# Low weight halves written over the raw weights of a four-slot ring, and eight places for the high halves

## The chip, the cores and the metric

The kernel runs on one core of a Trainium2 chip. Its time is the device time of one execution in microseconds (us). Three executions of the kernel before took 1191.81, 1192.47 and 1195.05 us; their median, 1192.47 us, is the time before. A difference of about 0.3% (3.6 us) is the least that a measurement of this kernel tells from none.

## What is computed

Two transformer blocks run one after the other on 256 tokens of width 1024, all in float32. The first has two layers (`first_block`), each a mixer and a squared-ReLU MLP with a layer norm behind each:

```python
for layer in range(DEPTH):
    ...
    h = layer_norm(DEEPNORM_ALPHA * h + mix, ln1_g[layer], ln1_b[layer])
    h = layer_norm(DEEPNORM_ALPHA * h + squared_relu_mlp(h, w_up[layer], w_down[layer]),
                   ln2_g[layer], ln2_b[layer])
```

`mix` is differential attention in layer 0 and attention over one key block of 256 in layer 1. Each MLP has 4096 hidden features. The second block (`second_block`) is a token mixer, which multiplies its input by one wide matrix `w_in` (queries, keys, values and a gate for retention, low-rank latents for a latent attention, two merge gates), and then a mixture of 32 experts of which each token takes two.

## The kernel before

**Weights as two halves.** Most products are formed three times in a reduced float32 type: a weight w is split into a high part (w rounded to that type) and a low part (w minus the high part), the input likewise, and `product` adds high x high, high x low and low x high in PSUM (lines 678 to 680; in the MLPs' first matrix `pairs_out` does the same with two matmuls, lines 807, 808 and 810).

**Blocks and halves.** The split weights and three plain ones come in 139 blocks of 1 MB or somewhat less, in one fixed order, and each split block has two halves of 128 x 1024. Block numbers set everything: 0 to 15 are attention of layer 0 (12 to 15 its output matrix), 16 to 47 the MLP of layer 0 (one block of `w_up`, one of `w_down` in turn), 48 to 63 attention of layer 1, 64 to 95 its MLP, 96 to 99 the latent columns of the mixer's matrix (`B_C`, 704 columns a half), 100 and 101 its first query and key columns (`B_RQK`), 102 to 104 a plain matrix `w_uq` that isn't split (`B_UQ`), 105 to 110 the remaining query and key columns, 111 to 138 the rest of the mixer. Here "block 105" and the like always mean these numbers; `half_index` numbers the halves of split blocks and skips 102 to 104.

**The path of one block.** `load` (line 377, on SP's queue) brings block b into slot b mod 4 of `ring`. ACT copies each half into one of the four places of `w_hi` (`high_part`, line 1507). DVE subtracts that from the raw half into one of the four places of `w_lo` (`low_part`, line 2000). PE multiplies with both. Three semaphores tie this together: `hi_ready` counts ACT's halves, `lo_ready` DVE's, `half_used` the halves that PE has done with. The waits of the kernel before:

```python
sp.wait_ge(S["lo_ready"], half_index(old, 1) + 1)      # load of block old + 4
act.wait_ge(S["half_used"], x - HIGHS + 1)             # HIGHS = 4
dve.wait_ge(S["half_used"], x - LOWS + 1)              # LOWS = 4
```

So a slot is free for the next load as soon as DVE has split its block, which is before PE multiplies with it; ACT and DVE may be four halves (two blocks) ahead of PE.

**The order of the work** is written out by hand for each engine, and each engine executes its own list in order. In an MLP, ACT's list for step v is: copy a part of the up product of step v once PE has finished it (line 1670), split the next block of `w_up`, ReLU, square and round the hidden values (lines 1674, 1676, 1680), split the block of `w_down`. DVE's list has the sums, the low parts, and two steps of a side computation `ada`, whose 512 KB loads come over POOL's queue. 

**The mixer's beginning.** PE multiplies with blocks 96 to 99 (`tile_first_out`), then with 100 and 101 (`rqk`, from `features_out`), then transposes the normalised latents (line 640, into `tp`), and then forms the queries of the latent attention with the plain blocks 102 to 104 (line 1102). Line 1102 waits for the latents' copies out of PSUM by ACT (`copied`, line 1450), for the rotation of block 101's product by DVE (`rotate`, lines 2336 to 2339), and for all pieces of blocks 102 to 104. SP's list there is: blocks 100, 101, then for each of 102, 103, 104 one load of 512 KB (line 377) and two loads of 128 KB in pieces of 32 elements (line 430), then block 105, then 106 to 110. ACT's list there is: split 97 to 101 (`high(B_C + 1, n=5)`), copy the latents out of PSUM once PE has used block 99 (lines 1739 to 1742), a root (line 1747), split block 105 (`high(rqk_block(2))`), and only then the copies of line 1450. DVE's list is alike: statistics of the latents, rotation of block 100's product, low part of 105, rotation of block 101's product.

The functions that the change touches, and what calls them, as the profile numbers them:

Of the kernel before, what the change touches and what calls it, by code (L numbers as in the profile page):

```python
# [13 lines left out]
PAIRS = D_FF // 256  # L14
RING = 4
HALF = 1024
HIGHS = 4
RUN = 32
GROUPS = 128 // RUN
COPIES = GROUPS + RUN - 1  # L20
LOWS = 4
EXPERTS = 32
SLOTS = 32
ROUNDS = SEQ // SLOTS
# [33 lines left out]
B_ATT = [0, 48]  # L58
B_MLP = [16, 64]
B_C = 96  # L60
B_RQK = 100
B_UQ = 102
# [25 lines left out]
def is_split(b):  # L88

    return b < B_UQ or B_UQ + 3 <= b < B_MOE  # L90


def slot_of(b):
    return b % RING


def split_index(b):
    return b if b < B_UQ else b - 3


def half_index(b, k):

    return 2 * split_index(b) + k


def rqk_block(i):

    return B_RQK + i if i < 2 else B_UQ + 1 + i


def whole_index(b):
    return b - B_UQ


def program(nc, A):
    f32, i32, f32r = mybir.dt.float32, mybir.dt.int32, mybir.dt.float32r
    ALU, ACT, AX = mybir.AluOpType, mybir.ActivationFunctionType, mybir.AxisListType
    ctx = ExitStack()
    with ctx:
        def sb(name, shape, dt=f32):  # L120
            return ctx.enter_context(nc.sbuf_tensor(name, shape, dt))
# [7 lines left out]
        consts = sb("consts", [128, CONST_COLS])  # L129
        with nc.sbuf_tensor("exp_ring", [128, 8, 2048], f32) as exp_ring:  # L130
            w1_slots = exp_ring
        ring = sb("ring", [128, RING, 2048])
        w_hi = sb("w_hi", [128, HIGHS, HALF], f32r)
        w_lo = sb("w_lo", [128, LOWS, HALF], f32r)
        h_tm = sb("h_tm", [128, QT, D])
        with nc.sbuf_tensor("u_rows", [128, QT, D], f32) as u_rows:
            u_tm = u_rows
# [191 lines left out]

            return w[:, cols].rearrange("(k p) n -> p k n", p=128)  # L330

        def raw_half(b, k):

            s = ring[:, slot_of(b), :]
            if B_C <= b < B_RQK:
                return s[:, 704 * k:704 * k + 704]
            if is_cols(b):
                return s.rearrange("p (k n) -> p k n", k=8)[:, :, 128 * k:128 * k + 128]
            return s[:, HALF * k:HALF * k + HALF]

        def is_cols(b):

            for a in B_ATT:
                if a + 4 <= b < a + 12:
                    return True
            for a in B_MLP:
                if b == a or (a < b < a + 31 and (b - a) % 2 == 1):
                    return True
            return B_RQK <= b < B_RV

        def high_half(b, k):

            return w_hi[:, half_index(b, k) % HIGHS, :]

        def low_half(b, k):

            return w_lo[:, half_index(b, k) % LOWS, :]

        def shaped(dst, raw):

            if len(raw.shape) == 3:
                return dst.rearrange("p (k n) -> p k n", k=raw.shape[1])
            return dst[:, 0:raw.shape[1]]
# [3 lines left out]
        def _(sp):  # L367
            def load(b, src, at=0):
                n = src.shape[1] * src.shape[2]
                if b >= RING:  # L370
                    old = b - RING
                    if is_split(old):
                        sp.wait_ge(S["lo_ready"], half_index(old, 1) + 1)
                    else:
                        sp.wait_ge(S["w_used"], whole_index(old) + 1)
                dst = ring[:, slot_of(b), 0:n].rearrange("p (k n) -> p k n", k=src.shape[1])
                sp.dma_start(dst, src).then_inc(w_full[slot_of(b)], 16)
# [6 lines left out]
            for layer in range(2):  # L384
                b = B_ATT[layer]
# [4 lines left out]
                for i in range(4):  # L390
                    load(b + i, w_row_tiles(wv, 2 * i, cols(cv, D)))
                for i in range(4):
                    load(b + 4 + 2 * i, w_cols(wq, cols(cq + 256 * i, 256)))
                    load(b + 5 + 2 * i, w_cols(wk, cols(ck + 256 * i, 256)))
# [3 lines left out]
                b = B_MLP[layer]  # L398
# [21 lines left out]
            def load_rqk(i):  # L420
                load(rqk_block(i), w_cols(w_in, cols(1024 * (i % 2) + 256 * (i // 2), 256)))
# [40 lines left out]
            for b, w, c in ((B_RV, w_in, 2048), (B_RG, w_in, 3072), (B_GR, w_in, 4800), (B_GM, w_in, 5824),  # L462
                            (B_RO, A["w_ret_o_2"][0, :, :], 0), (B_MO, A["w_mla_o_2"][0, :, :], 0)):
                for i in range(4):
                    half, k = divmod(i, 2)
# [63 lines left out]
            for q, half, done, count in ((0, 1, "out_ready", 1), (0, 0, "out_ready", 2), (1, 0, "out_scaled", 1),  # L529
                                         (1, 1, "out_ready", 3)):  # L530
                cols = slice(512 * half, 512 * half + 512)
# [91 lines left out]
        def _(pe):  # L623
# [63 lines left out]
                return x_hi[:, kt, cols], x_lo[:, kt, cols]  # L687

            def w_parts(b, k, cols):
                return high_half(b, k)[:, cols], low_half(b, k)[:, cols]  # L690

            def arrive(b):
                pe.wait_ge(w_full[slot_of(b)], 16 * (b // RING + 1))
# [1 line left out]
            def tokens_out(b, freed=None, by_tile=False, before=lambda i, j: None, cuts=(0, 512, 1024)):  # L695

                def part(i, j, q):
                    k, half = divmod(j, 2)
                    kt = 2 * i + k
                    n = cuts[half + 1] - cuts[half]  # L700
                    return product(acc[:, 2 * q + half, 0:n], x_parts(kt, slice(q * 128, (q + 1) * 128)),
                                   w_parts(b + i, k, slice(cuts[half], cuts[half + 1])),
                                   start=(kt == 0), stop=(kt == 7))
# [24 lines left out]
            def tile_first_out(b, turn, filler, cuts=(0, 512, 1024)):  # L728

                def part(i, j, q):  # L730
                    k, half = divmod(j, 2)
                    kt = 2 * i + k
                    n = cuts[half + 1] - cuts[half]
                    return product(acc[:, 2 * q + half, 0:n], x_parts(kt, slice(q * 128, (q + 1) * 128)),
                                   w_parts(b + i, k, slice(cuts[half], cuts[half + 1])),
                                   start=(kt == 0), stop=(kt == 7))
# [27 lines left out]
            def halves_out(b, x, freed=None, before=lambda i, k: None):  # L764

                for i in range(4):
                    half = i // 2
                    if freed and i % 2 == 0:
                        pe.wait_ge(S[freed], 2 * (half + 1))
                    for k in range(2):  # L770
                        before(i, k)
                        half_ready(b + i, k)
                        for e in range(2):
                            kt = 4 * (i % 2) + 2 * k + e
                            for q in range(QT):
                                tok = slice(q * 128, (q + 1) * 128)
                                last = product(acc[:, 2 * q + half, :], (x[0][:, kt, tok], x[1][:, kt, tok]),
                                               w_parts(b + i, k, slice(512 * e, 512 * e + 512)),
                                               start=(kt == 0), stop=(kt == 7))
                        last.then_inc(S["half_used"], 1)  # L780
# [289 lines left out]
            def rqk(i, between=lambda: None):  # L1070

                if i >= 2:
                    pe.wait_ge(S["rk_done" if i % 2 else "rq_done"], i // 2)
                features_out(rqk_block(i), pp[:, i % 2, :], before=lambda j: between() if j == 2 else None)
# [122 lines left out]
            for h in range(4):  # L1197
                pe.wait_ge(S["st_ready"], h + 1)
                bank = ret_bank[h]
                cols = slice(256 * h, 256 * h + 256)  # L1200
# [232 lines left out]
        def _(act):  # L1433
# [65 lines left out]
            def high_part(b, k):  # L1499

                if k == 0:
                    act.wait_ge(w_full[slot_of(b)], 16 * (b // RING + 1))
                x = half_index(b, k)
                if x >= HIGHS:
                    act.wait_ge(S["half_used"], x - HIGHS + 1)
                raw = raw_half(b, k)
                act.activation(shaped(high_half(b, k), raw), raw, ACT.Copy).then_inc(S["hi_ready"], 1)  # L1507

            def high(b, n=1):

                for bb in range(b, b + n):
                    for k in range(2):
                        high_part(bb, k)
# [8 lines left out]

            to_input_plain(count=2)
            high_part(B_ATT[0], 0)
            to_input_plain(count=2)
            high_part(B_ATT[0], 1)
            act.wait_ge(S["bias_mm"], 1)
            act.activation(bias_rows, pp[0:16, 0, :], ACT.Copy).then_inc(S["bias_copied"], 1)
# [217 lines left out]
            act.wait_ge(S["lat_stat"], 1)  # L1746
            act.activation(rstd[:, 0:4], sr[:, 0:4], ACT.Sqrt).then_inc(S["lat_rstd"], 1)
            high(rqk_block(2))
            for q in range(QT):
                tok = slice(q * 128, (q + 1) * 128)  # L1750
# [188 lines left out]
        def _(dve):  # L1939
# [53 lines left out]
            def low_part(b, k):  # L1993

                x = half_index(b, k)
                dve.wait_ge(S["hi_ready"], x + 1)
                if x >= LOWS:
                    dve.wait_ge(S["half_used"], x - LOWS + 1)
                raw = raw_half(b, k)
                dve.tensor_tensor(shaped(low_half(b, k), raw), raw, shaped(high_half(b, k), raw),  # L2000
                                  ALU.subtract).then_inc(S["lo_ready"], 1)

            def low(b, n=1):

                for bb in range(b, b + n):
                    for k in range(2):
                        low_part(bb, k)
# [279 lines left out]
            b = B_MLP[1] + 31  # L2287
# [160 lines left out]
            for q in range(QT):  # L2448
                for h in range(4):
                    j = 4 * q + h  # L2450
                    cols = slice(256 * h, 256 * h + 256)
# [327 lines left out]
```

## Time and profile before

| | |
|---|---|
| median of three executions | 1192.47 us (1191.81 to 1195.05) |
| the profiled execution | 1190.7 us, span 1188.9 us |
| PE (matmuls) busy | 1118.6 us, 94% of the span |
| PE (weight loads) busy | 898.8 us, 76% |
| DVE busy | 699.5 us, 59% |
| ACT busy | 556.3 us, 47% |
| POOL busy | 52.4 us, 4% |
| data moved | 285.17 MB, mean 240 GB/s |
| mean granted clock of TensorE | 0.974 of full speed |

The span is the time from the first to the last instruction of the profiled execution; 1.8 us lie outside it. "Busy" of an engine is the time in which at least one of its instructions ran. Matmuls are pipelined, so PE's busy time hides small losses, and the distance from one matmul's start to the next tells its pace. DMA figures are of the 16 DMA engines together.

### The profile page before, as it was taken

The page shows a single profiled execution, that of the slowest core. Times are in us where ns is not written, and L with a number is a line of the kernel's source. Part 1 is how long each engine was busy: PE and PEld are TensorE (multiplying, and loading weights), DVE is VectorE, ACT ScalarE, POOL GpSimd, SP SyncE. Part 2 cuts the span into 40 slices and gives each one's busy share as a digit, 9 for nine tenths or more (in the row PEclk, how much of TensorE's full clock was granted, in tenths as well). Part 3 has the DMA queues.
Part 4 walks back from the last instruction along what each step waited for, and adds up shares of the span by engine and source line. Part 5 has one row for each costly group of instructions (what it writes and reads, how often), then busy time and mean ns, then how long its engine had stood idle before and what let it go on. Part 6 is the DMA issues. An engine that isn't in the chain of part 4 may idle for free. (4 is left out here: it accounts for less than half of the span.)

```text
span 1188.9 us, 17973 instructions
## 1 busy us (share of the span) xinstructions
PE 1118.6 (94%) x7231; PEld 898.8 (76%) x7231; DVE 699.5 (59%) x1041; ACT 556.3 (47%) x953; POOL 52.4 (4%) x94
## 2 busy tenths in 40 slices
PE   7998899999999999999998999999999999889676
PEld 5987688888789987888887878988887866546333
DVE  3487867778766667778778626745456643312112
ACT  4567556556545646555655424345543322213112
POOL 5000000010000000010000000000000000000000
PEclk9999999999999999999998999999999989979988
DMA  9943378888755333888873652455647799999995
GB/s 273 290 168 104 107 224 295 292 280 292 244 163 191 108 117 130 321 293 275 285 262 100 137 177 72 142 206 180 209 139 262 280 374 369 389 398 386 417 416 225
DMA packets 126510, 285.17 MB, mean 240 GB/s; under 512 B 12222, under 2 KB 72891, under 8 KB 118369
## 3 DMA queue, kind: packets, MB, share of 16 engines
q1 hardware_dynamic: 116512, 249.29, 59.9%
q0 software_dynamic: 9920, 34.80, 9.1%
q8 instruction: 54, 0.88, 0.3%
q14 instruction: 24, 0.19, 0.0%
HBM read 281.87 MB, written 2.20 MB: 239 GB/s over the span
## 5 line engine op out<-in xcount | busy, mean ns | idle before, releaser
L2000 DVE TENSOR_TENSOR w_lo<-ring,w_hi 128x1024 fp32r<-128x1024 f32 (+1 forms) x272 | 320.3, 1212 | 101.1 <-ACT w_hi L1507 91.7
L1507 ACT ACTIVATE w_hi<-ring 128x1024 fp32r<-128x1024 f32 (+1 forms) x272 | 277.0, 1047 | 102.8 <-PE acc L680 77.2
L678 PE MATMUL acc<-w_hi,x_two 128*128 128x512 f32 (+2 forms) x320 | 128.5, 402 | 5.3 <-DVE x_two L1985 4.1
L680 PE MATMUL acc<-w_hi,x_two 128*128 128x512 f32 (+2 forms) x320 | 123.4, 386 | 0.0
L679 PE MATMUL acc<-w_lo,x_two 128*128 128x512 f32 (+2 forms) x320 | 123.3, 385 | 0.0
L678 PE MATMUL pp<-x_two,w_hi 128*128 128x256 f32 x384 | 112.5, 293 | 0.0
L679 PE MATMUL pp<-x_two,w_hi 128*128 128x256 f32 x384 | 108.5, 283 | 0.0
L680 PE MATMUL pp<-x_two,w_lo 128*128 128x256 f32 x384 | 108.5, 283 | 0.0
L678 PE MATMUL acc<-w_hi,hid_hi 128*128 128x512 f32 x256 | 99.8, 390 | 0.0
L680 PE MATMUL acc<-w_hi,hid_lo 128*128 128x512 f32 x256 | 99.6, 389 | 0.0
L679 PE MATMUL acc<-w_lo,hid_hi 128*128 128x512 f32 x256 | 99.6, 389 | 0.0
L808 PE MATMUL pp<-x_two,w_hi 128*128 128x512 f32 x256 | 90.0, 396 | 2.0 <-DVE x_two L1985 2.0
L808 PE MATMUL tp<-x_two,w_hi 128*128 128x512 f32 x256 | 89.8, 396 | 0.0
L678 PEld LDWEIGHTS pp<-x_two,w_hi 128*128 128x128 f32 x384 | 73.4, 191 | 4.8 <-issue 4.4
L678 PEld LDWEIGHTS acc<-w_hi,x_two 128*128 128x128 f32 x320 | 60.8, 190 | 21.2 <-DVE x_two L1985 5.6
L679 PEld LDWEIGHTS pp<-x_two,w_hi 128*128 128x128 f32 x384 | 73.5, 191 | 0.3 <-issue 0.2
L680 PEld LDWEIGHTS pp<-x_two,w_lo 128*128 128x128 f32 x384 | 73.4, 191 | 0.0
L679 PEld LDWEIGHTS acc<-w_lo,x_two 128*128 128x128 f32 x320 | 60.8, 190 | 11.9 <-issue 1.4
L680 PEld LDWEIGHTS acc<-w_hi,x_two 128*128 128x128 f32 x320 | 60.5, 189 | 11.8
L807 PE MATMUL pp<-x_two,w_lo 128*128 128x256 f32 x224 | 62.5, 279 | 0.0
L807 PE MATMUL tp<-x_two,w_lo 128*128 128x256 f32 x224 | 62.5, 279 | 0.0
L2020 DVE SCALAR_TENSOR_TENSOR mod<-stage,act_c,mod 128x1024 f32<-128x1024 f32 x48 | 61.4, 1280 | 0.0
(397 smaller groups left out, 2135.4 us busy)
## 6 DMA issues: line engine op xcount, KB each, us to landing
ring<-in_w_up_dram SPq DMA_DIRECT2D x32, 1024.0 KB, 5.7
ring<-in_w_down_dram SPq DMA_DIRECT2D x32, 1024.0 KB, 6.6
exp_ring<-in_w_dram SPq DMA_DIRECT2D x32, 1024.0 KB, 11.3
stage<-in_w_ada_dram POOLq DMA_DIRECT2D x48, 512.0 KB, 6.2
ring<-in_w_in_dram SPq DMA_DIRECT2D x24, 1024.0 KB, 5.3
ring<-in_w_in_a_dram SPq DMA_DIRECT2D x12, 1024.0 KB, 14.2
mod<-in_w_dram SPq DMA_DIRECT2D x19, 512.0 KB, 12.9
ring<-in_w_kv_shared_dram SPq DMA_DIRECT2D x8, 1024.0 KB, 6.2
```

Source lines behind the costliest of these rows:

```text
L678: pe.matmul(out, lhs[0], rhs[0], start=start, stop=False)
L679: pe.matmul(out, lhs[0], rhs[1], start=False, stop=False)
L680: return pe.matmul(out, lhs[1], rhs[0], start=False, stop=stop)
L807: pe.matmul(banks[:, c, 0:SEQ], lo, x_hi[:, kt, :], start=False, stop=False)
L808: last = pe.matmul(banks[:, c, :], hi, x_two[:, :, kt, :], start=(kt == 0), stop=(kt == KT - 1))
L1507: act.activation(shaped(high_half(b, k), raw), raw, ACT.Copy).then_inc(S["hi_ready"], 1)
L2000: dve.tensor_tensor(shaped(low_half(b, k), raw), raw, shaped(high_half(b, k), raw), ALU.subtract).then_inc(S["lo_ready"], 1)
L2020: dve.scalar_tensor_tensor(part, stage[:, i % 2, :], act_c[:, k:k + 1], part, ALU.mult, ALU.add)\
```

## The change

In blocks 12 to 99 (`in_place`) the low half is written over the raw half in the ring's slot, through `ring_lo`, a second name for the ring's bytes. `w_lo` is gone, and its place in memory makes `w_hi` eight halves deep there. Before block 12 and from block 100 on, the eight places are used as four for high halves and four for low ones, as before; `high_depth` sets from which half on ACT may count eight back (from block 14) and where that ends (before block 105). A slot whose block was split in place is freed for the next load only when PE has used both its halves.

```diff
-HIGHS = 4
+HIGHS = 8
...
-LOWS = 4
...
+def in_place(b):
+
+    return B_ATT[0] + 12 <= b < B_RQK
+
+
+def high_slot(b, k):
+
+    return half_index(b, k) % (HIGHS if in_place(b) else HIGHS // 2)
+
+
+def high_depth(x):
+
+    return HIGHS if half_index(B_ATT[0] + 14, 0) <= x < half_index(B_UQ + 3, 0) else HIGHS // 2
...
+        with nc.sbuf_tensor("ring_lo", [128, RING, 2048], f32r) as ring_lo:
+            low_ring = ring_lo
         ring = sb("ring", [128, RING, 2048])
         w_hi = sb("w_hi", [128, HIGHS, HALF], f32r)
-        w_lo = sb("w_lo", [128, LOWS, HALF], f32r)
...
         def high_half(b, k):
 
-            return w_hi[:, half_index(b, k) % HIGHS, :]
+            return w_hi[:, high_slot(b, k), :]
 
         def low_half(b, k):
 
-            return w_lo[:, half_index(b, k) % LOWS, :]
+            if in_place(b):
+                return raw_half(b, k, low_ring)
+            return w_hi[:, HIGHS // 2 + high_slot(b, k), :]
...
                 if b >= RING:
                     old = b - RING
-                    if is_split(old):
+                    if in_place(old):
+                        sp.wait_ge(S["half_used"], half_index(old, 1) + 1)
+                    elif is_split(old):
                         sp.wait_ge(S["lo_ready"], half_index(old, 1) + 1)
...
-                if x >= HIGHS:
-                    act.wait_ge(S["half_used"], x - HIGHS + 1)
+                if x >= high_depth(x):
+                    act.wait_ge(S["half_used"], x - high_depth(x) + 1)
...
-                if x >= LOWS:
-                    dve.wait_ge(S["half_used"], x - LOWS + 1)
+                if x >= HIGHS // 2 and not in_place(b):
+                    dve.wait_ge(S["half_used"], x - HIGHS // 2 + 1)
```

No instruction moves on any engine: every list has the same operations in the same order, with other tiles and other waits. The place that the prediction speaks of most is SP's list from the mixer's first blocks on. Before (from the top: blocks 100 and 101, then 102, 103 and 104 with their two small loads each, and block 105; in brackets the semaphore that an issue waits for):

```order
L377 DMA ring<-in_w_in_dram 128x8x256 [waits lo_ready] x2
L377 DMA ring<-in_w_uq_dram 128x8x128 [waits lo_ready]
L430 DMA ring<-in_w_uq_dram 128x8x32 x2
L377 DMA ring<-in_w_uq_dram 128x8x128 [waits lo_ready]
L430 DMA ring<-in_w_uq_dram 128x8x32 x2
L377 DMA ring<-in_w_uq_dram 128x8x128 [waits lo_ready]
L430 DMA ring<-in_w_uq_dram 128x8x32 x2
L377 DMA ring<-in_w_in_dram 128x8x256 [waits lo_ready]
```

And with the change:

```order
L398 DMA ring<-in_w_in_dram 128x8x256 [waits half_used] x2
L398 DMA ring<-in_w_uq_dram 128x8x128 [waits half_used]
L451 DMA ring<-in_w_uq_dram 128x8x32 x2
L398 DMA ring<-in_w_uq_dram 128x8x128 [waits half_used]
L451 DMA ring<-in_w_uq_dram 128x8x32 x2
L398 DMA ring<-in_w_uq_dram 128x8x128 [waits lo_ready]
L451 DMA ring<-in_w_uq_dram 128x8x32 x2
L398 DMA ring<-in_w_in_dram 128x8x256 [waits lo_ready]
```

Blocks 100 to 103 now wait for PE's use of blocks 96 to 99, where they waited for DVE's low halves of them; 104 and 105 wait for DVE's low halves of 100 and 101 as before, behind the others in the queue.

## Rows read from the trace of the kernel before

**Rows 1.** The page, part 1: busy us (share of span) xinstructions

```profile
PE 1118.6 (94%) x7231; PEld 898.8 (76%) x7231; DVE 699.5 (59%) x1041; ACT 556.3 (47%) x953; POOL 52.4 (4%) x94
```

**Rows 2.** Busy time by stage: stretch, length, PE PEld DVE ACT POOL, clock, DMA, GB/s

```profile
99.00:144.00 45.00, 39.18 (x189) 29.01 (x189) 34.98 (x76) 27.64 (x78) 0.00 (x0) 0.96 0.33 108
144.00:321.00 177.00, 176.29 (x895) 149.77 (x896) 134.36 (x131) 101.49 (x131) 14.74 (x28) 1.00 0.81 269
...
331.00:447.00 116.00, 114.70 (x791) 102.25 (x791) 78.23 (x136) 60.53 (x127) 1.04 (x2) 1.00 0.47 153
...
458.00:632.00 174.00, 174.00 (x884) 147.75 (x883) 131.45 (x131) 98.17 (x126) 13.19 (x25) 1.00 0.81 274
```

**Rows 3.** Waits of PE, whole span: releaser, us in total, times, longest

```profile
PE acc L678 <- DVE x_two L1985: 4.1, 3, 1.7
...
PE acc L678 <- DVE w_lo L2000: 0.6, 2, 0.4
```

**Rows 4.** Waits of ACT, 99 to 663 us, same columns

```profile
ACT w_hi L1507 <- PE acc L680: 15.2, 13, 1.7
```

**Rows 5.** Timeline, one step of the first MLP: start, length, what

```profile
238.46 0.39 PE L680 MATMUL acc<-w_hi,hid_lo 128*128 128x512 f32 x1
...
248.72 2.25 ACT L1507 ACTIVATE w_hi<-ring 128x1024 fp32r<-128x1024 f32 x2
...
250.65 2.35 DVE L2000 TENSOR_TENSOR w_lo<-ring,w_hi 128x1024 fp32r<-128x1024 f32 x2
...
255.30 0.39 PE L678 MATMUL acc<-w_hi,hid_hi 128*128 128x512 f32 x1
```

**Rows 6.** DMA issues, 217 to 262 us, then 170 to 176: count, KB each, us to landing

```profile
ring<-in_w_down_dram SPq DMA_DIRECT2D x4, 1024.0 KB, 7.3
...
ring<-in_w_up_dram SPq DMA_DIRECT2D x1, 1024.0 KB, 10.2
```

**Rows 7.** Timeline of SP's queue: blocks 103, 104 (its small loads), 105 onward

```profile
656.44 1.53 SPq L377 DMA_DIRECT2D ring<-in_w_uq_dram  x1
...
661.68 2.03 SPq L430 DMA_DIRECT2D ring<-in_w_uq_dram  x2
664.55 36.68 SPq L377 DMA_DIRECT2D ring<-in_w_in_dram  x5
```

**Rows 8.** Timeline of ACT around block 105; brackets: idle before, releaser

```profile
662.20 1.06 ACT L1507 ACTIVATE w_hi<-ring 128x1024 fp32r<-128x1024 f32 x1 [0.82 <-PE acc L680]
...
671.53 2.01 ACT L1507 ACTIVATE w_hi<-ring 128x1024 fp32r<-128x1024 f32 x2 [3.25 <-DMA ring<-in_w_in_dram]
674.05 1.40 ACT L1450 ACTIVATE scr<-tp,vec 128x128 f32<-128x128 f32 x5 [0.50 <-PE tp L640]
...
677.04 0.44 ACT L1450 ACTIVATE rows<-tp 128x128 f32<-128x128 f32 x2
```

**Rows 9.** Timeline of PE at the same place

```profile
673.52 0.93 PE L640 MATMUL tp<-consts,o_tm 128*128 128x128 f32 x7
...
677.59 17.38 PE L1102 MATMUL pp<-scr,ring 128*128 128x256 f32 x72 [1.10 <-ACT rows L1450]
```

**Rows 10.** Busy time by stretch, columns as in Rows 2

```profile
655.70:659.20 3.50, 3.50 (x24) 3.50 (x23) 1.69 (x2) 1.94 (x2) 0.00 (x0) 1.00 1.21 219
659.20:662.60 3.40, 3.40 (x24) 3.40 (x24) 2.41 (x2) 1.65 (x3) 0.00 (x0) 1.00 1.17 229
662.60:666.40 3.80, 3.80 (x34) 3.80 (x33) 2.32 (x5) 2.65 (x9) 0.00 (x0) 1.00 1.15 214
666.40:670.20 3.80, 3.80 (x34) 3.80 (x33) 3.39 (x15) 0.20 (x1) 0.00 (x0) 1.00 0.86 268
...
677.59:680.84 3.25, 3.25 (x8) 2.62 (x9) 2.05 (x4) 0.00 (x0) 0.00 (x0) 0.50 0.00 0
680.84:684.00 3.16, 3.16 (x16) 2.79 (x15) 0.00 (x0) 0.60 (x1) 0.00 (x0) 1.00 0.00 0
```

**Rows 11.** Block 101's load alone, and line 430's issues: ns min/median/max

```profile
ring<-in_w_in_dram SPq DMA_DIRECT2D x1, 1024.0 KB, 5.4
...
L430 SPq DMA_DIRECT2D ring<-in_w_uq_dram x6: 659/995/2332, 653.4 to 662.4; - x6
```

More of the change, by code:

```diff
@@ L330, in w_cols, with raw_half @@
             return w[:, cols].rearrange("(k p) n -> p k n", p=128)
-        def raw_half(b, k):
-            s = ring[:, slot_of(b), :]
+        def raw_half(b, k, store=ring):
+            s = store[:, slot_of(b), :]
             if B_C <= b < B_RQK:
@@ L351, in high_half @@
         def high_half(b, k):
-            return w_hi[:, half_index(b, k) % HIGHS, :]
+            return w_hi[:, high_slot(b, k), :]
         def low_half(b, k):
-            return w_lo[:, half_index(b, k) % LOWS, :]
+            if in_place(b):
+                return raw_half(b, k, low_ring)
+            return w_hi[:, HIGHS // 2 + high_slot(b, k), :]
         def shaped(dst, raw):
+            if len(dst.shape) == 3:
+                return dst
             if len(raw.shape) == 3:
@@ L689, in w_parts @@
             def w_parts(b, k, cols):
-                return high_half(b, k)[:, cols], low_half(b, k)[:, cols]
+                low = low_half(b, k)
+                if len(low.shape) == 3:
+                    assert cols.stop - cols.start == 128
+                    return high_half(b, k)[:, cols], low[:, cols.start // 128, :]
+                return high_half(b, k)[:, cols], low[:, cols]
             def arrive(b):
```

## The prediction, made before the changed kernel ran

> **What bounds the kernel now.** I read the busy shares first, then the stages, the waits of PE, and at last the places where the change puts a wait. PE is busy 94% of the span [rows 1], and by stage it has no gap to speak of where the change works: 176.3 of 177 us in the first MLP, 114.7 of 116 in the attention of layer 1, all of 174 in the second MLP [rows 2]. Only the stretch from 99 to 144 us, the end of layer 0's attention and the norm, has idle time, 5.8 of 45 us, and the waits say that this isn't the weights': in the whole run PE waited 0.6 us for a low half, against 4.1 us in a single line for split inputs that come out of the norms [rows 3]. So in blocks 12 to 99 weights are split well before PE wants them, and PE's own pace sets the time. What a wait there may cost is decided by how much lead is left.
>
> **Part 1: the deeper high halves and the dropped waits of ACT and DVE.** ACT waited 15.2 us in all for PE to free a high place between 99 and 663 us, in 13 waits of at most 1.7 us [rows 4]. With eight places most of these go. But nobody on PE's path waits for them: PE's wait for low halves is the 0.6 us above, over the whole run, and the lists are in the same order, so that in an MLP ACT splits a block only one block ahead of PE whatever the depth. I take 0, and 0.6 us as the most that can come back.
>
> **Part 2: the subtraction in place.** 176 low halves are written to the ring in place of `w_lo`, the same 1024 elements by the same operation. Two take 2.35 us before [rows 5]. Where the block is one of columns the destination is now in runs of 128 elements; the source has had that shape all along. I take no difference. If each took 0.2 us longer DVE would still be below PE (it is busy 131.5 of 174 us [rows 2], with some 64 halves in that stretch: 13 us more), so the far end is 0 too.
>
> **Part 3: the slot is freed later, MLPs and attention.** A load now starts when PE has finished with the slot's old block, not when DVE has split it. In the step shown, block 32's last product starts at 238.46 and ends 0.4 us later; block 36 goes into that slot, and ACT splits it at 248.72 [rows 5]. That leaves 9.9 us for a landing that takes 7.3 us in the median of those blocks [rows 6]; the blocks of `w_up` have more. Behind that there is more cover: the pair of low halves starts at 250.65, so the first is done at 251.8, and PE takes it up at 255.30 [rows 5], 3.5 us later. Only a landing of more than 9.9 + 3.5 = 13.4 us would stop PE. The longest of the ring's landings in the MLPs, when the side loads on POOL's queue begin, was 10.2 us [rows 6]. I take 0. The cover is this 13.4 us; if it went, each block would cost what its landing exceeds it by.
>
> **Part 4: the slot is freed later, at the mixer's beginning.** Here the queue matters. The load of block 103 had to wait for DVE's low halves of 99 and was issued at 656.44 [rows 7]. Now it waits until PE has used block 99. That moment is in the trace: it is what ACT's last half of block 101 waited for, at 662.20 [rows 8]. Behind it on SP's in-order queue stand the small loads of 103, the three of 104, and block 105. Block 105 was issued at 664.55 [rows 7], and its landing, at 671.5, is what ACT waited 3.25 us for [rows 8]. ACT's list then has the copies of the latents, which PE's line 1102 waits for: PE ends its transposes' first part after 673.52 and starts line 1102 at 677.59, released by ACT's copies [rows 9]. So block 105's landing, not its use, is what counts.
>
> When does it land now? The four transfers 102, 103, 104, 105 can be told apart in the DMA figures: about 3.5, 3.4, 3.8 and 3.8 us, at 219, 229, 214 and 268 GB/s [rows 10]; the small pieces make a block of 0.79 MB as long as one of 1.05 MB. A load of 1.05 MB with the engines to itself, block 101's, landed 5.4 us after its issue [rows 11]: start-up, transfer and landing together. In a chain without gaps the start-up is paid once at its head and the landing once at its end, so 105 lands at 662.2 + 3.4 (block 103) + 3.8 (block 104) + 5.4 = 674.8, 3.3 us later than before.
>
> From the landing to line 1102: ACT's two halves take 2.0 us, then the copies, which end at 677.48 having begun at 674.05, 3.4 us of work [rows 8], and 0.1 us to PE; 5.55 us. So line 1102 starts at 674.8 + 5.55 = 680.35 where it started at 677.59 [rows 9]: **+2.8 us**. The landing's 3.3 us shrink because ACT stood idle 0.5 us for PE's transposes [rows 8], and now doesn't. DVE's rotation of block 101's product stands behind the low half of 105 and moves with it. What follows line 1102 hangs on PE, its loads included, so nothing takes the 2.8 us back.
>
> The ends. Low: if nine issues went at the shortest rate seen, 0.66 us each [rows 11], six of them after 662.2 would let 105 go at 666.4, and with a lone landing of 5.4 us it lands at 671.8: 0 for PE. High: from 103's issue to 105's landing it was 15.1 us [rows 7, 8]; the same from 662.2 gives 677.3 and +5.3 us. I take 2.8 because the transfers ran one behind the other without a gap.
>
> A rule speaks against that. In the rows a block of 0.79 MB with small pieces takes 3.5 us. The Trainium skill (SBUF — State Buffer, section on the DMA setup-cost knee) has a transfer cost about 2 us and its bytes at 436 GB/s, which makes such a block 1.8 us of moving; by it 105 would land early and the sum would be 0, so the row and not the rule is used.
>
> **Part 5: TensorE's clock.** PE idles or transposes from 673.5 to 677.6, and the granted clock is 0.50 (1.2 GHz) from 677.59 to 680.84, where 3.25 us hold 8 matmuls against 16 in the next 3.16 us at full clock [rows 10]. That already costs 1.6 us. With 2.8 us more of idling the low clock may cover as much of line 1102 again, or end with it. I take no change; ends: -1.6 (none of the work is covered) and +1.7 (another stretch of the same length).
>
> **The sum** is +2.8 us, from part 4 alone, on the profiled execution's 1190.7 us: 1193.5. That execution is 1.8 us below the median of 1192.47; against the median I expect **1195.3 us**, 0.23% more, which is less than the 0.3% (3.6 us) that a measurement can tell.
>
> **The rivals.** *Slower, by the clock or the chain* (chance 0.27): the wait is nearer its upper end, or PE's longer idling before line 1102 brings one more stretch at 1.2 GHz. The place is the start of line 1102, the price 1.7 us on 2.8: 1192.5 + 4.5 = 1197.0, and with the chain's upper end 1197.8 (+5.3) to 1199.5 (+7.0). It decides as soon as clock and chain together add 0.8 us. For it speaks that the low clock there lasts for 3.25 us after only 4 us of little work, and that at 1.2 GHz nearly all of it falls on useful matmuls. The Trainium skill (TensorE: Matmul & The Clock Gate, section on the HAM clock gate) makes the low level the default, which only activity releases; by it the longer idling can't shorten the stretch, and +1.7 would be likelier than -1.6.
>
> *Slower, by the lead in the MLPs* (0.07): the later loads fall together with POOL's 512 KB loads and two of 1 MB that SP issues in the second MLP, and six blocks or so land beyond 13.4 us by 1 us each: 1195.3 + 6 = 1201. Against it: the worst landing is 10.2 us [rows 6], and DMA has 0.81 of the span in these stages [rows 2], so that it catches up.
>
> *Nothing* (0.12): the issues and not the transfers set block 105's landing, and it lands at 672 or before: 1192.5. That is also where the rule of the setup-cost knee leads.
>
> *Faster* (0.05): the dropped waits of ACT bring work forward and PE's gaps shrink. All that PE waited for low halves is 0.6 us, and the gaps of 5.8 us before 144 us lie on norms whose chain has no dropped wait; 3.6 us would need most of them. 1188.5 at the best.
>
> *It doesn't do what it says*: the depth of eight may never be used in the MLPs, since the lists' order holds ACT one block ahead. That is part of my forecast, and changes no number.
>
> **How the numbers follow.** The forecast, +1.5 to +3.5 us, has 0.49, and with *nothing* it makes 0.61 for within 0.3%; the two slower rivals 0.34; faster 0.05. The range takes the zero of part 4 with the runs' own spread (-1.5 us, as 1191.0) and the chain's upper end with the clock's (+7.0, 1199.5).
>
> **What would show it.** Right: line 1102 of the old numbering starts near 680.4, ACT waits about 6.5 us for block 105's load before that, everything before 673.5 stays in place within 0.5 us, SP's waits are on PE where they were on DVE, and ACT's waits for high places are gone. Wrong: PE waiting for low halves or for the ring's landings inside an MLP (the second MLP then no longer fully busy), low halves that take more than 1.25 us each, or line 1102 at 677.6.

## The result, and the profile after

With ten executions of each, the changed kernel has a median of **1197.01 us** (1188.08 to 1198.89) and the kernel before 1187.64 us (1181.80 to 1195.05); its first three executions, which the prediction started from, were among its longer ones. The ratio of after to before is **1.0063, 95% interval 1.0039 to 1.0086**: slower by 0.63%, some 7.5 us, and more than the 0.3% that can be told from none. It is worked out over the executions and isn't the quotient of the two medians, which lie 9.4 us apart: the changed kernel's ten executions fall into two groups, three of 1188.1 to 1191.9 us at a mean granted clock of 0.976 to 0.979 and seven of 1196.6 to 1198.9 us at 0.967 to 0.970. The profiled execution took 1198.86 us with a span of 1197.1 us and a mean granted clock of 0.967, against 1190.7, 1188.9 and 0.974; a second profile of the same kernel, e10 below, took 1190.40 us at 0.977.

In the changed kernel's profile the loads are line 398 (377 before) and 451 (430), the products lines 699 to 701 (678 to 680), the transposes line 661 (640), the copies of the latents line 1475 (1450), the high halves line 1532 (1507), the low halves line 2025 (2000), and the latent queries line 1127 (1102).

**Where the time did not go.** Busy time by stretch of the kernel after (columns as in [rows 2]), the first MLP, attention of layer 1, the second MLP:

```profile
144.00:321.00 177.00, 176.73 (x896) 149.94 (x896) 134.20 (x133) 99.43 (x130) 14.76 (x28) 1.00 0.81 267
331.00:447.00 116.00, 115.12 (x792) 102.45 (x792) 77.90 (x136) 59.25 (x126) 1.05 (x2) 1.00 0.45 146
457.80:631.80 174.00, 174.00 (x883) 147.76 (x882) 131.45 (x131) 96.65 (x127) 13.19 (x25) 1.00 0.80 272
```

These are [rows 2] again, PE full in the second MLP and DVE busy for the same 131.45 us. From PE's last use of block 16 to that of block 47, and from 64 to 95, it is 170.98 us before and after. The costliest groups of the page (count, then busy us and mean ns) show what the write in place costs:

```profile
L2025 DVE TENSOR_TENSOR ring_lo<-ring,w_hi 128x1024 fp32r<-128x1024 f32 (+1 forms) x176 | 204.4, 1205 | 24.2 <-ACT w_hi L1532 24.1
L2025 DVE TENSOR_TENSOR w_hi<-ring,w_hi 128x1024 fp32r<-128x1024 f32 x96 | 114.9, 1222 | 83.7 <-ACT w_hi L1532 67.6
```

The first group has the 8 shorter latent halves in it; its 168 full halves alone take 1220 ns each when written over their own raw half, against 1222 ns for one written elsewhere: no difference. The waits of ACT from 99 to 663 us:

```profile
ACT w_hi L1532 <- DMA ring<-in_w_in_dram: 5.5, 2, 3.3
...
ACT w_hi L1532 <- DMA ring<-in_w_q_b_dram: 4.2, 1, 4.2
...
ACT w_hi L1532 <- DMA ring<-in_w_down_dram: 2.2, 1, 2.2
```

The 15.2 us of [rows 4], waits of high halves for PE, are gone, and with them 2.2 us more that had ended with products into `pp`; some waits for the now later loads have come, and PE noticed neither: from 150 to 850 us it has no wait for a low half in the list of waits.

**Where it went.** SP's queue from block 102 on (start, length, line; x2 are the small loads):

```profile
657.33 0.66 SPq L398 DMA_DIRECT2D ring<-in_w_uq_dram  x1
658.03 2.04 SPq L451 DMA_DIRECT2D ring<-in_w_uq_dram  x2
661.21 0.54 SPq L398 DMA_DIRECT2D ring<-in_w_uq_dram  x1
661.79 2.07 SPq L451 DMA_DIRECT2D ring<-in_w_uq_dram  x2
663.90 3.18 SPq L398 DMA_DIRECT2D ring<-in_w_uq_dram  x1
667.12 2.13 SPq L451 DMA_DIRECT2D ring<-in_w_uq_dram  x2
669.30 1.42 SPq L398 DMA_DIRECT2D ring<-in_w_in_dram  x1
```

Block 103 goes at 661.21 in place of 656.44, when PE has used block 99, and block 105 at 669.30 in place of 664.55 [rows 7]. ACT, and then PE, at that place:

```profile
676.25 2.00 ACT L1532 ACTIVATE w_hi<-ring 128x1024 fp32r<-128x1024 f32 x2 [9.89 <-DMA ring<-in_w_in_dram]
678.16 1.38 ACT L1475 ACTIVATE scr<-tp,vec 128x128 f32<-128x128 f32 x5
...
680.08 1.63 ACT L1475 ACTIVATE scr<-tp,vec 128x128 f32<-128x128 f32 x5 [0.20 <-PE tp L661]
681.60 0.45 ACT L1475 ACTIVATE rows<-tp 128x128 f32<-128x128 f32 x2
```

```profile
672.53 0.93 PE L661 MATMUL tp<-consts,o_tm 128*128 128x128 f32 x7
...
679.17 1.88 PE L661 MATMUL tp<-consts,o_tm 128*128 128x128 f32 x7 [5.71 <-ACT scr L1475]
682.15 18.61 PE L1127 MATMUL pp<-scr,ring 128*128 128x256 f32 x72 [1.10 <-ACT rows L1475]
```

ACT waits 9.89 us for block 105 where it waited 3.25 [rows 8], and PE waits 5.71 us for the copies that stand behind it in ACT's list. From the start of block 101's last product to line 1127 it is 9.74 us, 4.19 before. At last the clock there:

```profile
677.60:687.80 10.20, 7.53 (x20) 5.78 (x21) 6.17 (x10) 4.28 (x16) 0.00 (x0) 0.50 0.00 0
687.80:700.80 13.00, 13.00 (x61) 11.38 (x60) 2.05 (x4) 2.23 (x4) 0.00 (x0) 1.00 0.00 1
```

The granted clock is 0.50, that is 1.2 GHz, for 10.2 us. Of that 5.65 us lie in line 1127, where it was 3.25 [rows 10]; at half the clock the 2.4 us more cost 1.2. The 72 matmuls take 18.61 us against 17.38 [rows 9].

**The account of the profiled executions.** PE reaches the place 1.0 us earlier, from small shifts at the start and in the norm before it. From the end of block 101's use to the end of block 105's it takes 48.35 us, 41.93 before: +6.4. Of that 5.55 are the longer wait and 1.23 the slower line 1127; 0.36 come back in the next line (1139), which waits 0.50 us for DVE's rotation where it waited 0.86. The rest of the mixer costs 226.37 against 226.15, and the experts to the end 249.6 against 247.1. Together −1.0 + 6.4 + 0.2 + 2.5 = +8.1, and the spans differ by 8.2. The experts' last part isn't the change's: it took 241.2 to 249.6 us over all twelve profiles of this study, 241.2 in a second profile of this same kernel (e10). In the two shortest, e10 and e6 (241.7), the granted clock stayed at 1.00 from 900 to 1000 us, and in the ten others it fell there for 3.4 to 13.7 us; why it does so in some executions wasn't tried.

### The profile page after: what moved, and what is told of

It is laid out like the page before. It is cut to its first block and busy times, and to the rows that moved or that the text cites. A ratio compares the mean times of both kernels' runs of the same rounds, so it can differ in the third digit from the quotient of the medians.

```text
span 1197.1 us, 17798 instructions
## 1 busy us (share of the span) xinstructions
PE 1124.8 (94%) x7231; PEld 901.2 (75%) x7231; DVE 698.5 (58%) x1041; ACT 552.1 (46%) x953; POOL 52.4 (4%) x94
## 5 line engine op out<-in xcount | busy, mean ns | idle before, releaser
L1532 ACT ACTIVATE w_hi<-ring 128x1024 fp32r<-128x1024 f32 (+1 forms) x272 | 272.6, 1047 | 98.6 <-PE acc L701 60.4
L2025 DVE TENSOR_TENSOR ring_lo<-ring,w_hi 128x1024 fp32r<-128x1024 f32 (+1 forms) x176 | 204.4, 1205 | 24.2 <-ACT w_hi L1532 24.1
L2025 DVE TENSOR_TENSOR w_hi<-ring,w_hi 128x1024 fp32r<-128x1024 f32 x96 | 114.9, 1222 | 83.7 <-ACT w_hi L1532 67.6
L699 PE MATMUL pp<-x_two,w_hi 128*128 128x256 f32 x384 | 112.5, 293 | 1.1 <-DVE w_hi L2025 1.1
L700 PE MATMUL pp<-x_two,w_hi 128*128 128x256 f32 x384 | 108.5, 283 | 0.0
L700 PE MATMUL acc<-ring_lo,hid_hi 128*128 128x512 f32 x256 | 99.6, 389 | 0.0
L700 PE MATMUL acc<-w_hi,x_two 128*128 128x512 f32 x192 | 74.8, 389 | 0.0
L701 PE MATMUL pp<-x_two,w_hi 128*128 128x256 f32 x256 | 72.4, 283 | 0.0
L832 PE MATMUL tp<-x_two,ring_lo 128*128 128x256 f32 x224 | 62.5, 279 | 0.0
L832 PE MATMUL pp<-x_two,ring_lo 128*128 128x256 f32 x224 | 62.5, 279 | 0.0
L1405 PE MATMUL tp<-big,scr 128*32 128x512 f32 x80 | 45.9, 715 | 17.1 <-DMA o_tm<-in_w_dram 17.1
## 6 DMA issues: line engine op xcount, KB each, us to landing
ring<-in_w_in_a_dram SPq DMA_DIRECT2D x12, 1024.0 KB, 14.4
mod<-in_w_dram SPq DMA_DIRECT2D x19, 512.0 KB, 12.6
```

What stands on the lines that cost most here:

```text
L699: pe.matmul(out, lhs[0], rhs[0], start=start, stop=False)
L700: pe.matmul(out, lhs[0], rhs[1], start=False, stop=False)
L701: return pe.matmul(out, lhs[1], rhs[0], start=False, stop=stop)
L832: pe.matmul(banks[:, c, 0:SEQ], lo, x_hi[:, kt, :], start=False, stop=False)
L1405: last = pe.matmul(y_bank[half][32 * e:32 * e + 32, :], turned[:, 128 * f + 32 * e:128 * f + 32 * e + 32], w2_slots[e][:, 1024 * f + 512 * ...
```

## The experiments

Two theories. **A, the queue**: block 103's later load makes block 105 late, and through the lists of ACT and DVE delays PE's line 1127; the clock adds to it. **B, the write in place or the depth**: low halves written over raw ones, or eight places, cost time somewhere else. The table is of all runs. The ratio is to the kernel before on the same chip, with its 95% interval; the other columns are of each profile, in us: from PE's last use of block 101 to that of block 105 (the stage), from 103's issue to 105's landing, from the start of the last product of block 101 to the start of the latent queries (the gap), and their 72 matmuls (the line). PE ends with block 101 at 671.7 to 679.6 us in these profiles, so stretches are compared and not times of day; those that the expectations of e1 to e3 name were missed by 1 to 2 us.

| kernel | ratio, interval | stage | 103 to 105 | gap | line |
|---|---|---|---|---|---|
| before | | 41.93 | 15.1 | 4.19 | 17.38 |
| after | 1.0063, 1.0039 to 1.0086 | 48.35 | 15.0 | 9.74 | 18.61 |
| e1 stop before the latents | 0.9973, 0.9957 to 0.9990 | 39.98 | 15.1 | 4.19 | 15.78 |
| e2 105 split later | 0.9984, 0.9962 to 1.0005 | 39.97 | 13.9 | 4.19 | 15.78 |
| e3 the wait alone | 1.0044, 1.0019 to 1.0069 | 46.81 | 14.4 | 9.08 | 17.36 |
| e4 four back | 1.0045, 1.0025 to 1.0066 | 47.47 | 14.4 | 9.12 | 18.33 |
| e5 e1 and e2 | 0.9983, 0.9964 to 1.0001 | 39.98 | 15.0 | 4.19 | 15.78 |
| e6 before, 105 split later | 0.9995, 0.9975 to 1.0014 | 40.34 | 14.6 | 4.19 | 15.78 |
| e7 changed, gap filled | 1.0072, 1.0046 to 1.0098 | 49.93 | 14.7 | 14.14 | 15.78 |
| e8 e5, gap filled | 1.0003, 0.9985 to 1.0022 | 40.60 | 15.2 | 4.81 | 15.78 |
| e9 filled, shorter | 1.0022, 1.0004 to 1.0041 | 44.57 | 14.2 | 8.78 | 15.78 |
| e10 changed, again | 1.0062, 1.0040 to 1.0085 | 47.89 | 15.2 | 9.94 | 17.94 |

**e1: the change without the latent blocks.** Blocks 96 to 99 are split as before, and 12 to 95 in place.

```diff
-    return B_ATT[0] + 12 <= b < B_RQK
+    return B_ATT[0] + 12 <= b < B_C
...
-    return HIGHS if half_index(B_ATT[0] + 14, 0) <= x < half_index(B_UQ + 3, 0) else HIGHS // 2
+    return HIGHS if half_index(B_ATT[0] + 14, 0) <= x < half_index(B_C + 2, 0) else HIGHS // 2
```

> In place only in blocks 12 to 95: blocks 96 to 99 are split as before, so the loads of 100 to 103 wait for DVE's low halves again. If the loss is SP's queue at the mixer's beginning (theory A), block 105 lands near 671 us again, PE's line for the latent queries starts within 0.7 us of 677.6, and the time is that of before, ratio 0.997 to 1.003. If the in-place halves or the later freed slots of blocks 12 to 95 cost something (theory B), most of the 0.6% stays: 1.004 or more.

The loss is gone: ratio 0.9973. Block 105's high halves on its ACT, and the busy time by stretch from the line's start on (columns as in [rows 2]):

```profile
670.38 2.01 ACT L1532 ACTIVATE w_hi<-ring 128x1024 fp32r<-128x1024 f32 x2 [3.41 <-DMA ring<-in_w_in_dram]
```

```profile
676.28:680.00 3.72, 3.72 (x17) 3.31 (x18) 2.05 (x4) 0.60 (x1) 0.00 (x0) 1.00 0.00 0
```

ACT waits 3.41 us for block 105 as before [rows 8], and the line starts 4.19 us after the last product, at a clock of 1.00. 168 of the 176 low halves are still written in place and eight places are in use, so theory B falls: what costs is in blocks 96 to 99 alone. The traces say so too: from PE's last use of block 15 to that of block 95 it is 496.8 to 497.0 us in all twelve profiles, with halves in place or without, at any depth.

**e2: the whole change, but block 105 is split later.** ACT's copies and DVE's rotation of block 101's product no longer stand behind 105's halves.

```diff
-            high(rqk_block(2))
             for q in range(QT):
...
             assert groups[0] == TP_LATENTS
+            high(rqk_block(2))
...
             rotate_rqk(0)
-            low(rqk_block(2))
             rotate_rqk(1)
+            low(rqk_block(2))
```

> The change whole, but ACT splits block 105 after its copies of the latents and DVE forms its low half after the rotation of block 101's product. Block 105 still lands near 676 us. Theory A (the late landing costs only because ACT's and DVE's lists hold PE's next line behind it): that line starts near 676.6, which is 5.5 us earlier than in the changed kernel, the low clock covers it for about 3.4 us instead of 5.7, and the ratio to before is 0.995 to 1.002. Theory B (cost spread over the blocks): 1.004 or more. A third way, that the line then waits for the small pieces of block 104, gives a start near 673 to 675 plus nothing, so it can't be told here but in the trace.

Block 105 still lands late, at 674.13, which is 2.4 us behind the end of block 101's use (before it came 2.2 us ahead of it), but nobody on the way to line 1127 waits for it:

```profile
672.08 1.40 ACT L1475 ACTIVATE scr<-tp,vec 128x128 f32<-128x128 f32 x5 [6.71 <-PE tp L661]
```

```profile
675.62 15.78 PE L1127 MATMUL pp<-scr,ring 128*128 128x256 f32 x72 [1.10 <-ACT rows L1475]
```

ACT copies the latents at 672.08, as soon as PE has transposed them, and the line starts 1.5 us after 105's landing, at a gap of 4.19 us again; its clock, expected low for 3.4 us, stayed at 1.00. So the late load costs time through the two in-order lists and in no other way. Which of the two would have done alone wasn't tried. In the changed kernel DVE's rotation of block 101's product ended at 681.75 and ACT's last copy at 682.05, both just ahead of the line's start at 682.15, which speaks for both being needed.

**e3: the later wait alone, in the kernel before.** Nothing is in place; the loads of 100 to 103 merely wait for PE.

```diff
-                    if is_split(old):
+                    if B_C <= old < B_RQK:
+                        sp.wait_ge(S["half_used"], half_index(old, 1) + 1)
+                    elif is_split(old):
```

> The kernel before with one thing changed: the loads of blocks 100 to 103 wait for PE's use of 96 to 99 instead of DVE's low halves. No half is written in place, four high and four low places. Theory A: it has the whole loss, ratio 1.003 to 1.009, block 105 lands near 675 to 676, PE's line for the latent queries starts 4 to 5 us later than in the kernel before. Theory B: no loss, 0.998 to 1.002.

The loss is there: 1.0044, stage +4.9 us. SP's queue, and ACT:

```profile
662.99 0.54 SPq L379 DMA_DIRECT2D ring<-in_w_uq_dram  x1
663.57 2.14 SPq L432 DMA_DIRECT2D ring<-in_w_uq_dram  x2
665.75 3.01 SPq L379 DMA_DIRECT2D ring<-in_w_uq_dram  x1
668.81 2.13 SPq L432 DMA_DIRECT2D ring<-in_w_uq_dram  x2
670.99 1.51 SPq L379 DMA_DIRECT2D ring<-in_w_in_dram  x1
```

```profile
677.38 2.00 ACT L1509 ACTIVATE w_hi<-ring 128x1024 fp32r<-128x1024 f32 x2 [8.31 <-DMA ring<-in_w_in_dram]
```

The same 3 us for the first issue of block 104, the same long wait of ACT. Theory A is shown from both sides: the wait without the change costs it (e3), the change without the wait (e1), or without what hangs on it (e2), doesn't.

**e4: the change with four places back.**

```diff
-    return HIGHS if half_index(B_ATT[0] + 14, 0) <= x < half_index(B_UQ + 3, 0) else HIGHS // 2
+    return HIGHS // 2
```

> The change whole, but ACT counts four halves back everywhere, so the eight places are never more than half used ahead. My theory, that the depth is never on PE's path: the same as the changed kernel, 1.003 to 1.009 of before, and ACT's waits for PE before its high halves are back at about 15 us between 99 and 663 us. If the depth gave something that the late loads took back, this one is slower than the changed kernel by that: over 1.010.

Its waits of ACT are those of before [rows 4], taken from 99 to 670 us because this profile reaches the place 5.9 us later, and its ratio of 1.0045 lies within the changed kernel's interval:

```profile
ACT w_hi L1532 <- PE acc L701: 15.3, 13, 1.7
ACT w_hi L1532 <- PE pp L701: 2.2, 2, 1.8
```

PE's time in the MLPs is 170.97 and 170.98 us. The depth of eight is worth nothing that PE shows.

**e5, e6: is there a better kernel?** e5 is e1 and e2 together, e6 the kernel before with e2's edit.

> In place only to block 95, and block 105 split later in ACT's and DVE's lists: the two mends together. If each mended the same loss (theory A), both together give no more than the better one: 0.996 to 0.999 of before, and the stretch from the end of block 101's products to PE's line for the latent queries is the 4.2 us that it is in each of them and in the kernel before. If the two gains add, that stretch is under 4 us and the ratio below 0.995.

> The kernel before, with block 105 split later and nothing else. In its trace ACT's copies already waited for PE's transposes and not for block 105, so I expect nothing: 0.998 to 1.002, the stretch before the latent queries 4.2 us. If the late split of 105 and not the mended loss made the second experiment fast, this one is at 0.996 to 0.998 as well. If it is 1.000 and the first experiment's 0.997 stands, the in-place halves of blocks 12 to 95 give something by themselves.

Neither gains on e1 or on before, and e6 shows why: with block 105 on time, ACT's 2 us on it fit into the wait for the transposes, so that the later place frees nothing. Both have the gap of 4.19 us, like before. No version beat the kernel before by more than 0.3%; e1, with an interval from 0.9957 to 0.9990, came nearest. The last case that e6's expectation names came, e6 at 0.9995 and e1 at 0.9973, but the reason given there isn't borne out: the stretch up to block 95 is no shorter in e1 (above). Over e1's executions the mean granted clock has a median of 0.977, over those of the kernel before beside it 0.974, so the clock is the likelier place of the 0.3%; that wasn't tried.

**e7, e8, e9: the clock.** While PE waits for ACT's copies it multiplies a constant into an accumulator that nobody reads; e7 fills the changed kernel's gap, e8 that of e5, and e9 is e7 with less (the added lines from the top: e7, e8, e9).

```diff
                 transposes([(128 * j, lat[:, q, 384 + 128 * j:512 + 128 * j]) for j in range(4)])
+                busy(14 if q == 0 else 2, acc[:, 0, :])
...
+                busy(2 if q == 0 else 2, acc[:, 0, :])
...
+                busy(6 if q == 0 else 1, acc[:, 0, :])
```

> The changed kernel with 14 and 2 products of no use on PE, into a bank that is free there, while it waits for ACT's copies of the latents. It isolates TensorE's clock: the line for the latent queries starts where it did (9.7 us behind the end of block 101's products, up to 0.4 more), but at full clock, so that it takes 15.5 to 16 us instead of 18.6. Ratio to before 1.002 to 1.006, some 2 us below the changed kernel. If the wait alone makes the loss, the line takes as long as in the changed kernel and the time is the same.

> The fifth with 2 and 2 products of no use in the 4.2 us before the latent queries. If low clock still costs there (1.6 us in the profile of the kernel before), it goes away: the line takes 15.5 us in this profile, ratio 0.994 to 0.998. If the products delay the transposes instead, the line starts over 4.6 us behind the end of block 101's products and nothing is gained.

e7 was badly sized: its fill ran 11.06 us, past the copies, and the line began 14.1 us after the last product. What it shows is only that the 72 matmuls then took 15.78 us. e8 had nothing to win, since e5's line ran at full clock anyway, and put its own fill on the path: the gap is 4.81 us. Both missed the ratio expected of them, 1.0072 against 1.002 to 1.006 and 1.0003 against 0.994 to 0.998.

> The seventh with 6 and 1 products of no use instead of 14 and 2, which filled 11.1 us where PE waits 5.7 and so held the line back by 4.4 us. These fill 4.8 us. The line for the latent queries now starts 9.7 us behind the end of block 101's products, as in the changed kernel, and runs at full clock in 15.8 us, against 18.6. Ratio to before 1.003 to 1.006, and 1 to 3 us below the changed kernel beside it. If the start moves by more than 0.5 us the products are still too many.

> The changed kernel once more, on the chip of the run above. By its own interval 1.004 to 1.009 of before. Products of block 105 end 46.8 to 48.4 us behind those of 101, as in the changed kernel, the wait alone and the four-back kernel, where the kernel before and the mended ones have 40 to 42.

PE in e9 (line 680 is the fill, line 1128 the latent queries), and the clock of the line's beginning:

```profile
672.92 4.83 PE L680 MATMUL acc<-consts 128*128 128x464 f32 x12
...
680.82 15.78 PE L1128 MATMUL pp<-scr,ring 128*128 128x256 f32 x72 [0.70 <-ACT rows L1476]
```

```profile
680.82:684.00 3.18, 3.18 (x15) 2.82 (x16) 1.77 (x4) 0.32 (x1) 0.00 (x0) 1.00 0.03 5
```

and in e10, the changed kernel beside it on the same chip:

```profile
677.10:687.30 10.20, 6.16 (x17) 4.73 (x18) 6.38 (x10) 5.47 (x16) 0.00 (x0) 0.50 0.00 0
```

With the gap filled the clock stays at 1.00 and the line takes 15.78 us, without it 17.94. The medians are 1190.79 and 1193.30 us, 2.5 apart, and the ratios 0.4% apart with intervals that just touch. In the profiles the gap is 1.2 us shorter too, 8.78 against 9.94: 105 landed 1.1 us sooner after 103's issue, which goes with e9's ratio of 1.0022 lying below the 1.003 expected. So against a line at full clock some 2 us are the clock's, and the rest is the wait; the profile of before paid 1.6 us of that too.

## Why the prediction was wrong in size

It said 1195.3 us, +0.23%, and no measurable difference as the likeliest case; the kernel is 0.63% slower. The number lies close to the 1197.01 us measured by luck: it was added to a median of three, 1192.47 us, that came down to 1187.64 with ten, and on that one the same forecast would have said 1190.4. What counts is the difference: +2.8 us was forecast, and the ratio makes it 4.6 to 10.2 us.

- **Parts 1 to 3** held. No high place is waited for and PE gained nothing (e4 puts the waits back and loses nothing); a full low half in place costs 1220 ns; PE never waited for weights in the MLPs. The landings grew longer there, one of them 12.1 us, still inside the 13.4 us of cover that part 3 worked out.
- **Part 4** had the mechanism, the place and the direction: 103 behind PE's use of 99, 105 behind it, ACT's wait for 105 (6.5 us forecast, 9.89 measured), then line 1127. The step that failed is "In a chain without gaps the start-up is paid once at its head and the landing once at its end". It made 12.6 us from 103's issue to 105's landing. Measured: 15.0, and 13.9 to 15.2 in every run. The upper end, 15.1 us, was what [rows 7, 8] showed of that very chain; I had set it aside for a sum of parts. Two parts were short. Block 105's landing took 6.93 us (669.30 to 676.23), as it had before (6.96), not the 5.4 of a lone load. And from 103's issue to 105's it took 8.09 us where the sum had 7.2; it had been 8.11 before as well, there with waits for slots in it and now with a long issue, shown below. That is 1.5 and 0.9 us, the 2.4 missing. From the landing to the line it was 5.92 us, 5.55 forecast; the rest, 0.4 us, lies in ACT's copies, which waited 0.20 us for PE's transposes; in e9, at full clock, it was 5.84 all the same, so the clock isn't shown to be the reason. PE came to the place 1.0 us sooner, and with it 103's issue; ACT came to its wait 1.9 us sooner (666.36 in place of 668.28), so that the 6.5 us forecast became 9.89, 1.4 of the rest from the landing (676.23 in place of 674.8) and 1.9 from ACT. Counted from block 101's last product, line 1127 was forecast 2.8 us later and came 5.55 later.
- **Part 5** took 0 for the clock between ends of −1.6 and +1.7. The line is 1.23 us longer in the profile of after than in that of before, and in the changed kernel's two profiles 2.16 and 2.83 us longer than at full clock. The Trainium skill (TensorE: Matmul & The Clock Gate, section on the HAM clock gate) has the clock low by default and released by activity, by which the prediction called +1.7 likelier than −1.6 without taking it into the sum; e9, where added work alone keeps the clock at 1.00, agrees.
- **The rivals.** *Slower, by the clock or the chain* is what came, both parts of it: the chain at its upper end (+5.3 there, 5.55 measured) and about 1.2 for the clock. Its chance was 0.27 and should have been the larger, since its chain had been measured as a whole. *Nothing* rested on the issues being short and on the rule of the setup-cost knee (Trainium skill, SBUF — State Buffer). The trace differs: the six issues ahead of 105 took 8.09 us, and 105 landed at 676.23, 15.0 us after the first of them, not at 672. *Lead in the MLPs* and *faster* didn't happen.
- **What would show it**: ACT's high waits gone and SP's waits on PE came as said; line 1127 started at 682.15 and not near 680.4, and what should have stayed within 0.5 us before 673.5 came 1.0 us earlier.

## What to carry to other kernels

When a slot is freed later, look not at the load that waits but at the last one behind it in the same queue, and at whose in-order list that one's arrival holds up; here that was block 105, two blocks behind, and it held up copies of latents that need no weight at all. Where the trace has a chain of transfers as a whole, from first issue to last landing, shift the whole and don't rebuild it from lone parts. Freeing a slot later cost nothing where blocks had lead, as in these MLPs; where they had none, another order in the consumers' lists took the loss back (e2).

## What was not expected of the hardware

**A long issue while the DMA engines run dry.** The first load of block 104 took 3.18 us to issue (2.3 to 3.2 in all seven profiles, of six kernels, in which 103 waits for PE), 0.96 before, and 0.8 to 1.05 in e1, e5, e6 and e8. It wasn't waiting for its slot: DVE's low halves of block 100 were done at 658.63 and the issue began at 663.90, right behind 103's last. Busy time by stretch of the kernel after, columns as in [rows 2], the last two the DMA engines' share and GB/s (the share adds up the times of all packets and can pass 1):

```profile
664.00:666.00 2.00, 2.00 (x19) 2.00 (x18) 1.86 (x10) 0.00 (x0) 0.00 (x0) 1.00 1.23 251
666.00:668.00 2.00, 2.00 (x19) 2.00 (x19) 1.73 (x6) 0.21 (x1) 0.00 (x0) 1.00 0.20 32
668.00:670.00 2.00, 2.00 (x19) 2.00 (x18) 1.62 (x4) 0.00 (x0) 0.00 (x0) 1.00 0.94 241
```

From 666 to 668 us the engines have a share of 0.20, and the issue ends at 667.08. Before, 104 was issued 0.6 us after 103's last, when DVE had freed its slot, and the engines stayed at 1.15 or more of a share up to 666.4 [rows 10]. Why an issue that follows at once takes longer wasn't tried.

**The low clock comes or not for the same wait.** At a gap of 4.19 us the clock fell to 0.50 in the profile of before at 677.4, just ahead of the line, and not at all there in those of e1, e2, e5 and e6, whose lines all took 15.78 us. At gaps of 9.1 to 9.9 us without a fill it fell in all four profiles, for 6.8 us in e3 and 10.2 in the others. What decides it at the shorter gap stays open, and with it 1.6 us of the stage of before.
